# Token rows of two PEER tiles read from PSUM by VectorE's dots, in a two-layer diffusion backbone on one core

## Chip, cores and metric

The kernel runs on one core of one Trainium2 chip. The metric is the device time of one execution in microseconds, lower is better.

## The reference, cut to what matters

Two layers over 512 latent tokens of width 1024 (with 256 context tokens beside them in layer 0). Layer 0 mixes by neighbourhood attention, layer 1 by a Fourier transform. Behind each mixer stands the same feed-forward part (PEER), and it is the one that the change touches: each token chooses 16 of 16384 experts for each of 8 heads by product keys, takes the dot of its own row with the expert's row of `u_tab`, and adds up rows of `v_tab` weighted by gate times gelu of that dot.

```python
def block(xt):                     # xt: 128 tokens x 1024
    q = (xt @ w_query).reshape(t, PEER_HEADS, 2, PEER_HALF)
    s = jnp.einsum('thpk,pek->thpe', q, sub_keys).astype(jnp.float32)
    ...
    top_s, pos = lax.top_k(cand_s, PEER_TOPK)
    idx = jnp.take_along_axis(cand_i, pos, axis=-1)
    g = jax.nn.softmax(top_s, axis=-1).astype(xt.dtype)
    act = jax.nn.gelu(jnp.einsum('thkd,td->thk', u_tab[idx], xt), approximate=False)
    return jnp.einsum('thk,thkd->td', g * act, v_tab[idx])
```

## The kernel before, in words

Everything is float32. The 512 tokens are four tiles of 128, a token to a partition. A tile and a head make an item: 16 dots per token, 32 items per layer. The order of the items is written out by hand in `ORDER` (L45): items 0 to 23 mix tile 0, tile 2 and then tile 1, items 24 to 31 are tile 3. Tile 0's heads are items 0, 1, 3, 5, 6, 8, 9, 11; tile 1's are 12, 14, 15, 17, 18, 20, 22, 23; tile 2's are 2, 4, 7, 10, 13, 16, 19, 21.

**The u rows.** For step k of item n GpSimd issues one indirect DMA (`gather`, L634, called by `u_row_of`). It reads one column of the index tile `idx` in SBUF and fetches for each of the 128 tokens the 4 KB row of `peer_u` that the token has chosen, 512 KB in all, into one of a few buffers (`slots`, L90; six in turn in items 2 to 23). Before it issues, GpSimd waits until the dot that used this buffer last is done (`u_free`, L650).

**The dots.** VectorE's `dot(n, k)` (L1496) waits for the row (`u_in`), multiplies it in place by the tile's normed tokens `hx[t]` (128x1024 in SBUF) and sums along the row, in one custom instruction (L1508; in the profile CUSTOM_DVE_ANT_0 and a short DVE_READ_ACCUMULATOR2_ANT that writes the sum, in the rows of the program's order two ISA rows). Between the dots, after every fourth, VectorE does a quarter of the top-k choice for an item two ahead (`halves`, `other_halves`, `choose`, `other_choose`, L1511 to L1573; L1570 in the last is a multiply of two SBUF tensors, 128x512).

**The v rows.** The tiles take the second half in different ways. For tile 2, GpSimd gathers `peer_v` rows too, one at every second step from 5 steps behind an item of tile 2 on (`V_AT`, L66 to L70; three buffers), ScalarE makes a diagonal matrix of the gates (L1219), and TensorE adds the row in PSUM (L1003). Tiles 0 and 1 are "dense": their gates are spread by TensorE and ScalarE into two matrices over all 16384 experts (`one_hots_0`, `spread_0`, `keep_0` from item 14 on for tile 0; `one_hots`, `spread_1`, `keep_1` in items 24 and 25 for tile 1), and from item 25 or so on TensorE multiplies them by the whole value table, which SP loads in rows of 512 KB (L1076). Tile 3 gathers its v rows and VectorE adds them into PSUM (`add_row`, L1640: `acc` in PSUM, the row in SBUF).

**The other banks.** PSUM has eight banks of 128x512 words. Queries come in bank 2 (L870), turned queries in bank 3 (L879), for 15 chunks, the last at item 13; key scores in bank 4; turned tokens in 6 and 7 (L858, copied out by ScalarE at L1133, `turned_h`); `spread_0` uses 5 and 6 from item 14 on, `spread_1` 2 and 3 from item 24 on; tile 2's and 3's sums are in 0 and 1.

Each engine runs its own program in order. ScalarE's follows the same (n, k) steps: gelus, exps, diagonals, copies of queries and scores, one-hots. At (13, 0) it copies tile 3's tokens to where tile 0's were (L1317) and counts up `hx3_ok`, for which VectorE waits before item 24 (L1504).

Of the kernel before, what the change touches and what calls it, by code (L numbers as in the profile page):

```python
# [6 lines left out]
ALU = mybir.AluOpType  # L7
ACT = mybir.ActivationFunctionType
# [8 lines left out]
NT = SEQ // P  # L17
# [10 lines left out]
DEPTH = 2  # L28
# [4 lines left out]
TOPK = 16  # L33
# [11 lines left out]
ORDER = [(0, 0), (0, 1), (2, 0), (0, 2), (2, 1), (0, 3), (0, 4), (2, 2), (0, 5), (0, 6), (2, 3), (0, 7),  # L45
         (1, 0), (2, 4), (1, 1), (1, 2), (2, 5), (1, 3), (1, 4), (2, 6), (1, 5), (2, 7), (1, 6), (1, 7)]
N1 = len(ORDER)
ORDER = ORDER + [(3, h) for h in range(PH)]
# [14 lines left out]
NCHUNK = len(CHUNKS)  # L63
# [119 lines left out]
def build(nc, x, cT, ctx_in, normT, w_mod, bmodT, w_qkv, w_o, bias_in, w_fno, w_query, keysT,  # L183
          peer_u0, peer_u1, peer_v0, peer_v1, norm_fin, dft_ch, dft_pos, ident_in, iota_in, out):
    peer_u, peer_v = [peer_u0, peer_u1], [peer_v0, peer_v1]
    with ExitStack() as ctx:
# [3 lines left out]
        def sem(name):  # L190
            return ctx.enter_context(nc.semaphore(name))
# [50 lines left out]
        hx = [r5[:, 0:1024], r1[:, 6144:7168], r1[:, 9728:10752], r5[:, 0:1024]]  # L242
        hx3_first = r1[:, 4096:5120]
# [15 lines left out]
        u_row = [r3[:, 1024 * i:1024 * (i + 1)] for i in range(4)] + row[0:2] + [r1[:, 1024:2048], r3[:, 4096:5120], r3[:, 5120:6144]]  # L259
# [37 lines left out]
        ps = ctx.enter_context(nc.psum_tensor("ps", [P, 8, 512], F32))  # L297
# [67 lines left out]
        q_ok = sem("q_ok")  # L365
        qT_ps = sem("qT_ps")
        qT_ok = sem("qT_ok")
# [7 lines left out]
        hn_ok = sem("hn_ok")  # L375
        hT_ps = sem("hT_ps")
        hT_ok = sem("hT_ok")
        hx3_ok = [sem(f"hx3_ok{L}") for L in range(DEPTH)]
        gd_sub = sem("gd_sub")
        gd_exp = sem("gd_exp")  # L380
        gd_gel = sem("gd_gel")
# [56 lines left out]
        def gg_pre(n):  # L438
            return (gg_mem[1] if n >= N1 else gates2)[:, (n % 4) * TOPK:(n % 4 + 1) * TOPK]
# [3 lines left out]

        def gg_top(n):
            return gg_mem[n >= N1][:, 64 + (n % 4) * TOPK:64 + (n % 4 + 1) * TOPK]

        def out_of(l, i):
            return ps[:, JOB_BANK[l][i % 4], :]
# [634 lines left out]
        def _(act):  # L1083
            act.wait_ge(s_small, 16 * NSMALL)
            act.activation(silu[:], craw[:], ACT.Silu).then_inc(s_silu, 1)
            for L in range(DEPTH):
# [43 lines left out]
                def turned_h(i):  # L1130
                    act.wait_ge(hT_ps, NT * L + i + 1)
                    for a in range(2):
                        act.activation(hxT[TORD[i]][:, 4 * a:4 * a + 4, :], ps[:, 6 + a, :].rearrange("p (k n) -> p k n", k=4),  # L1133
                                       ACT.Copy).then_inc(hT_ok, 1)
# [47 lines left out]
                def take_queries(t, c4):  # L1182
                    act.wait_ge(q_ps, NCHUNK * L + CHUNK_NO[t, c4] + 1)
                    act.activation(q_sb, ps[:, 2, :], ACT.Copy).then_inc(q_ok, 1)

                def take_turned(t, c4):
                    act.wait_ge(qT_ps, NCHUNK * L + CHUNK_NO[t, c4] + 1)
                    act.activation(qT_sb, ps[:, 3, :].rearrange("p (a n) -> p a n", a=4), ACT.Copy).then_inc(qT_ok, 1)
# [8 lines left out]
                def chunk(t, c4):  # L1197
                    take_queries(t, c4)
                    take_turned(t, c4)
                    take_scores(t, c4)  # L1200

                def gate_exp(n):
                    t, h = ORDER[n]
                    act.wait_ge(idx_ok, NITEM * L + n + 1)
                    act.activation(gg_top(n), gg_top(n), ACT.Exp, bias=gneg[:, t * PH + h:t * PH + h + 1],
                                   accum_out=gsum[:, n % 4:n % 4 + 1])

                def gelu(n):
                    act.wait_ge(u_free, NROW * L + (n + 1) * TOPK)
                    act.activation(gg_pre(n), gg_pre(n), ACT.Gelu).then_inc(gel_ok, 1)  # L1210

                def make_diag(z):
                    act.wait_ge(w_ok, 2 * PH * L + z // TOPK + 1)
                    if z >= Z_LATE + 2:
                        act.wait_ge(v_pe, HK * L + z - 1)
                    elif z >= 4:
                        act.wait_ge(v_pe, HK * L + z - 3)
                    gate = gg_pre(ITEM[2, z // TOPK])[:, z % TOPK:z % TOPK + 1]
                    act.activation(diag_of(z), ident[:], ACT.Copy, scale=gate).then_inc(dg_in, 1)  # L1219

                def exps(t):
                    act.wait_ge(gd_sub, 2 * L + t + 1)
                    act.activation(gd_e[t], gd_e[t], ACT.Exp).then_inc(gd_exp, 1)

                def gelus(t):
                    act.wait_ge(u_free, NROW * L + (ITEM[t, PH - 1] + 1) * TOPK)
                    act.activation(gd_pre[t], gd_pre[t], ACT.Gelu).then_inc(gd_gel, 1)

                def take_gates(t, i, a0, a1):
                    act.wait_ge(tr_ps, 3 * L + i + 1)  # L1230
                    act.activation(tr[t][:, a0:a1, :], ps[:, 7, a0 * P:a1 * P].rearrange("p (a n) -> p a n", n=P),
                                   ACT.Copy).then_inc(tr_ok, 1)
# [69 lines left out]
                turned_h(2)  # L1302
                chunk(0, 1)
                turned_h(3)
                for n in range(NITEM + 1):
                    for k in range(TOPK):
                        if k == 0 and n and ORDER[n - 1][0] >= 2:
                            gelu(n - 1)
                        if k == 8 and n < NITEM and ORDER[n][0] >= 2:
                            gate_exp(n)  # L1310
                        if (n, k) == (10, 8):
                            exps(0)
                        if (n, k) == (12, 0):
                            gelus(0)
                        if (n, k) == (13, 0):
                            act.wait_ge(hn_ok, NT * L + NT)
                            act.activation(hx[3], hx3_first, ACT.Copy).then_inc(hx3_ok[L], 1)  # L1317
                        if (n, k) == (13, 8):
                            take_gates(0, 0, 0, 3)
                        if (n, k) == (22, 8):  # L1320
                            exps(1)
                        if (n, k) == (23, 14):
                            take_gates(1, 1, 0, 2)
                        if (n, k) == (N1, 0):
                            gelus(1)
                        if (n, k) in V_AT:
                            make_diag(V_AT[n, k])
                        if n in CHUNK_AT and k == 1:
                            take_queries(*CHUNK_AT[n])
                        if n in CHUNK_AT and k == 6:  # L1330
                            take_turned(*CHUNK_AT[n])
                        if n in CHUNK_AT and k == 11:
                            take_scores(*CHUNK_AT[n])
                        if (n, k) in W0_AT:
                            g = W0_AT[n, k]
                            one_hots_0(g)
                            if g:
                                keep_0(g - 1)
                            if g == NGRP - 1:
                                keep_0(g)  # L1340
                        for g in W1_AT.get((n, k), []):
                            if g % 2 == 0:
                                one_hots_1(g)
                            if g == 0:
                                take_gates(1, 2, 2, 3)
                            if g:
                                keep_1(g - 1)
                            if g == NGRP - 1:
                                keep_1(g)
                        for z in LATE_AT.get((n, k), []):  # L1350
                            make_diag(z)
                    if n == 28:
                        done_square(0, 2)
# [7 lines left out]
        def _(dve):  # L1361
# [3 lines left out]
            for L in range(DEPTH):  # L1365
# [130 lines left out]
                def dot(n, k):  # L1496
                    t, h = ORDER[n]
                    s = n * TOPK + k
                    if s == 0:
                        dve.wait_ge(hn_ok, NT * L + 1)  # L1500
                    if s == APART:
                        dve.wait_ge(hn_ok, NT * L + NT)
                    if s == N1 * TOPK:
                        dve.wait_ge(hx3_ok[L], 1)  # L1504
                    c = U_SLOT[s]
                    out = gd_pre[t][:, h * TOPK + k:h * TOPK + k + 1] if t < 2 else gg_pre(n)[:, k:k + 1]
                    dve.wait_ge(u_in[c], 16 * (U_USES[c] * L + U_NTH[s] + 1))
                    dve.tensor_tensor_reduce(u_row[c], u_row[c], hx[t], 1.0, 0.0, ALU.mult, ALU.add,  # L1508
                                             out).then_inc(u_free, 1)

                def halves(n):  # L1511
# [185 lines left out]
                else:  # L1697
# [9 lines left out]
                    for k in range(6):  # L1707
                        dot(0, k)
# [142 lines left out]
```

## Time and profile before

| | us |
|---|---|
| median of 3 runs | 3451.72 (3448.18 to 3473.21) |
| the profiled execution | 3443.12 |
| its span | 3440.9 |
| VectorE busy | 2480.2 (72%) |
| GpSimd busy | 1838.0 (53%) |
| TensorE busy | 2534.6 (74%) |
| ScalarE busy | 849.7 (25%) |
| DMA, mean over the span | 303 GB/s |

The span is cut by the slices of the page as follows: up to some 560 us layer 0's conditioning, projections and attention; to 1330 its items 0 to 23; to 1950 tile 3 and the dense product; then layer 1's mixer to 2060, its items 0 to 23 to 2830, and the same tail. Busy shares are means over stages that have different limits, so that 72% of VectorE or 53% of GpSimd over the span say little about any one of them. Times of single instructions are read best from the least, median and longest of a line, and what holds an engine from the waits of one stretch.

### The profile page before, as it was taken

What the parts mean: (1) busy time and instruction counts of PE and PEld (TensorE: products, weight loads), DVE (VectorE), ACT (ScalarE), POOL (GpSimd) and SP (SyncE); (2) the same over time, 40 slices, a digit from 0 to 9 for tenths busy, and PEclk for the clock granted to TensorE, in tenths of its full rate; (3) what the DMA queues carried; (4) which work ended last, traced back from release to release, by engine and by line L of the source; (5) the groups of instructions that cost most, each with busy time, mean ns of one, the idle gap of its engine ahead of it and who ended that gap; (6) DMA issues with size and microseconds to landing.
All of it is one profiled execution on the core that took longest, in us unless ns stands there. A gap on an engine that the chain in (4) does not pass through costs nothing.

```text
span 3440.9 us, 26983 instructions
## 1 busy us (share of the span) xinstructions
PE 2534.6 (74%) x7540; PEld 1287.9 (37%) x7540; DVE 2480.2 (72%) x5343; ACT 849.7 (25%) x2010; POOL 1838.0 (53%) x1659
## 2 busy tenths in 40 slices
PE   8999998476665525999998497676654419999992
PEld 3546684132222223544443243232222215444440
DVE  3564347878888897766666639888888996766767
ACT  2003341111135574400000211111155746000000
POOL 0001124777777775544544116777777765445454
PEclk9999999798887857999999698898887659999996
DMA  8662007899999987999999438999999987999997
GB/s 310 244 244 98 0 25 246 294 343 348 347 325 353 352 298 250 323 391 385 396 405 398 163 113 280 352 347 348 349 346 325 329 284 264 379 393 393 406 399 288
DMA packets 295941, 1044.12 MB, mean 303 GB/s; under 512 B 30336, under 2 KB 30720, under 8 KB 295424
## 3 DMA queue, kind: packets, MB, share of 16 engines
q0 software_dynamic: 231744, 847.35, 67.6%
q1 hardware_dynamic: 64064, 195.21, 14.8%
q8 instruction: 57, 0.93, 0.1%
q14 instruction: 76, 0.62, 0.0%
HBM read 1040.34 MB, written 2.10 MB: 303 GB/s over the span
## 4 chain that ended last, share of the span: by engine, by line
PE 29%; DMA 23%; POOL 22%; DVE 15%; issue 9%; ACT 1%; SPq 0%; DVEq 0%; ACTq 0%; POOLq 0%
POOL r L634 16%; DMA r<-peer_v,idx 12%; DMA r<-peer_u,idx 8%; POOL modb L634 6%; DVE r L1508 5%; PE ps L1076 5%; PE ps L1003 5%; PE ps L780 2%; PE ps L790 2%; PE ps L848 2%; PE ps L870 2%; DVE ps L1640 2%; DMA modb<-peer_v,idx 2%; PE ps L798 2%; PE ps L933 2%
## 5 line engine op out<-in xcount | busy, mean ns | idle before, releaser
L634 POOL DMA_INDIRECT r<-peer_u,idx x788 | 918.6, 1166 | 608.1 <-DVE r L1508 218.1
L1508 DVE CUSTOM_DVE_ANT_0 r<-r 128x1024 f32<-128x1024 f32 x788 | 950.6, 1224 | 349.3 <-DMA r<-peer_u,idx 343.8
L634 POOL DMA_INDIRECT r<-peer_v,idx x360 | 406.4, 1129 | 322.0 <-DVE ps L1640 213.3
L1076 PE MATMUL ps<-r 128*128 128x512 f32 x1152 | 507.1, 595 | 10.3 <-DMA r<-peer_v 10.3
L1003 PE MATMUL ps<-r 128*128 128x512 f32 x512 | 299.8, 717 | 214.5 <-DMA r<-peer_v,idx 188.3
L1076 PE MATMUL ps<-modb,r 128*128 128x512 f32 x896 | 395.0, 593 | 4.3 <-DMA modb<-peer_v 4.1
L1508 DVE CUSTOM_DVE_ANT_0 modb<-modb,r 128x1024 f32<-128x1024 f32 x236 | 285.4, 1226 | 65.1 <-DMA modb<-peer_u,idx 62.4
L1076 PEld LDWEIGHTS ps<-r 128*128 128x128 f32 x1152 | 219.5, 191 | 289.5 <-issue 274.3
L1640 DVE SCALAR_TENSOR_TENSOR ps<-r,ps 128x1024 f32<-128x1024 f32 x182 | 234.5, 1288 | 108.4 <-DMA r<-peer_v,idx 105.1
L634 POOL DMA_INDIRECT modb<-peer_u,idx x236 | 265.4, 1124 | 78.5 <-issue 69.3
L1003 PE MATMUL ps<-modb,r 128*128 128x512 f32 x256 | 157.0, 745 | 183.6 <-DMA modb<-peer_v,idx 168.7
L1013 PE MATMUL ps<-r 128*128 128x128 f32 x512 | 107.5, 378 | 233.6 <-ACT r L1250 233.6
L634 POOL DMA_INDIRECT modb<-peer_v,idx x152 | 180.3, 1186 | 134.9 <-DVE ps L1640 67.3
L1076 PEld LDWEIGHTS ps<-modb,r 128*128 128x128 f32 x896 | 169.4, 190 | 221.6 <-issue 207.2
L1003 PEld LDWEIGHTS ps<-r 128*128 128x128 f32 x512 | 99.5, 215 | 376.5 <-issue 324.2
L870 PE MATMUL ps<-r 128*128 128x512 f32 x512 | 235.4, 614 | 3.8 <-ACT r L1133 2.5
L1210 ACT ACTIVATE r<-r 128x16 f32<-128x16 f32 x16 | 3.4, 216 | 881.6 <-DVE r L1508 881.6
L1013 PEld LDWEIGHTS ps<-r 128*128 128x128 f32 x512 | 98.8, 281 | 262.8 <-ACT r L1250 243.4
L1245 ACT ACTIVATE r<-iota,r 128x128 f32<-128x128 f32 x512 | 155.6, 387 | 0.0
L1003 PEld LDWEIGHTS ps<-modb,r 128*128 128x128 f32 x256 | 51.3, 221 | 267.5 <-issue 190.4
L870 PEld LDWEIGHTS ps<-r 128*128 128x128 f32 x512 | 101.4, 201 | 128.9 <-issue 128.9
L605 POOL DMA_DIRECT2D r<-w_mod x20 | 17.9, 896 | 227.7 <-DVE modb L1410 183.7
(204 smaller groups left out, 3488.7 us busy)
## 6 DMA issues: line engine op xcount, KB each, us to landing
r<-peer_v SPq DMA_DIRECT2D x144, 512.0 KB, 6.8
modb<-peer_v SPq DMA_DIRECT2D x112, 512.0 KB, 6.8
r<-w_mod POOLq DMA_DIRECT2D x20, 2048.0 KB, 8.5
r<-w_query SPq DMA_DIRECT2D x8, 2048.0 KB, 13.2
r<-peer_u,idx POOLq DMA_INDIRECT x788, 6.2
r<-w_qkv SPq DMA_DIRECT2D x6, 2048.0 KB, 11.6
r<-w_mod SPq DMA_DIRECT2D x4, 2048.0 KB, 16.2
r<-bias_in SPq DMA_DIRECT2D x3, 2048.0 KB, 11.6
```

What stands on the lines that cost most here:

```text
L634: pool.indirect_dma_start(out=dst, out_offset=None, in_=table, in_offset=bass.IndirectOffsetOnAxis(ap=idx[:, t, col:col + 1], axis=0)).the ...
L780: ins = pe.matmul(dst[:, 0:width], w[:, k, blk * P:(blk + 1) * P], src[:, k, :], start=(k == 0), stop=(k == KD - 1))
L790: ins = pe.matmul(dst, lhs, w[:, k, :], start=(k == 0), stop=(k == KD - 1))
L798: ins = pe.matmul(dst, w[:, k, blk * P:(blk + 1) * P], hT[:, k, :], start=(k == 0), stop=(k == KD - 1))
L848: ins = pe.matmul(ps[:, OUT_BANK[L][t] + half, :], lhs(k), w_out(half, k), start=(k == 0), stop=(k == KD - 1))
L870: ins = pe.matmul(ps[:, 2, :], hxT[t][:, k, :], wq[:, c4, k, :], start=(k == 0), stop=(k == KD - 1))
L1003: ins = pe.matmul(ps[:, half, :], diag_of(z), v_row[c][:, half * BIG:(half + 1) * BIG], start=(z == 0), stop=(z == HK - 1), skip_group_che ...
L1013: ins = pe.matmul(ps[:, 5 + g % 2, :].rearrange("p (a q) -> p q a", q=4)[:, q, :], ab0[g % 2][:, 1, q, :], ab0[g % 2][:, 0, q, :], start=T ...
L1076: ins = pe.matmul(ps[:, 4 + 2 * i + half, :], w_sp[i][:, a, :], d_row[D_SLOT[a]][:, half * BIG:(half + 1) * BIG], start=(a == 0), stop=(a ...
L1245: ins = act.activation(ab[:, s, q, :], iota128[:], ACT.Abs, scale=-1.0, bias=tr[0][:, s, 4 * g + q:4 * g + q + 1])
L1508: dve.tensor_tensor_reduce(u_row[c], u_row[c], hx[t], 1.0, 0.0, ALU.mult, ALU.add, out).then_inc(u_free, 1)
L1640: dve.scalar_tensor_tensor(acc, v_row[c], gate, acc, ALU.mult, ALU.add).then_inc(v_dve, 1)
```

## The change

ScalarE copies the token rows of tile 0 into PSUM banks 5 and 6, once all four tiles of turned tokens are out of banks 6 and 7, and those of tile 1 into banks 2 and 3 at step (13, 12), when the last queries and turned queries are out of them. The dots of tile 0 from item 3 on and those of tile 1 from item 14 on take their second source from there: per layer 6 items and 7 items, 96 and 112 dots. Items 0 and 1, 12, and all of tiles 2 and 3 read SBUF as before. The semaphore `hx3_ok` becomes `hx_kept`, which counts all three copies: VectorE waits for 1 at item 3, for 3 at item 14 and for 2 at item 24.

```diff
@@ semaphores
-        hx3_ok = [sem(f"hx3_ok{L}") for L in range(DEPTH)]
+        hx_kept = [sem(f"hx_kept{L}") for L in range(DEPTH)]
@@ beside gg_top
+        HX_PS = [(3, ps[:, 5:7, :]), (14, ps[:, 2:4, :])]
+
+        def tokens_of(n):
+            t = ORDER[n][0]
+            if t < 2 and n >= HX_PS[t][0]:
+                return HX_PS[t][1].rearrange("p a n -> p (a n)")
+            return hx[t]
@@ ScalarE, behind turned_h(3)
+                def to_psum(t):
+                    if t == 0:
+                        act.wait_ge(hT_ok, 2 * NT * (L + 1))
+                    else:
+                        act.wait_ge(q_ok, NCHUNK * (L + 1))
+                        act.wait_ge(qT_ok, NCHUNK * (L + 1))
+                    act.activation(HX_PS[t][1], hx[t].rearrange("p (a n) -> p a n", a=2), ACT.Copy).then_inc(hx_kept[L], 1)
+
+                to_psum(0)
                 for n in range(NITEM + 1):
...
                             act.wait_ge(hn_ok, NT * L + NT)
-                            act.activation(hx[3], hx3_first, ACT.Copy).then_inc(hx3_ok[L], 1)
+                            act.activation(hx[3], hx3_first, ACT.Copy).then_inc(hx_kept[L], 1)
                         if (n, k) == (13, 8):
                             take_gates(0, 0, 0, 3)
+                        if (n, k) == (13, 12):
+                            to_psum(1)
@@ VectorE, dot(n, k)
                     if s == N1 * TOPK:
-                        dve.wait_ge(hx3_ok[L], 1)
+                        dve.wait_ge(hx_kept[L], 2)
                     c = U_SLOT[s]
                     out = gd_pre[t][:, h * TOPK + k:h * TOPK + k + 1] if t < 2 else gg_pre(n)[:, k:k + 1]
+                    if t < 2 and s == HX_PS[t][0] * TOPK:
+                        dve.wait_ge(hx_kept[L], 1 + 2 * t)
                     dve.wait_ge(u_in[c], 16 * (U_USES[c] * L + U_NTH[s] + 1))
-                    dve.tensor_tensor_reduce(u_row[c], u_row[c], hx[t], 1.0, 0.0, ALU.mult, ALU.add,
+                    dve.tensor_tensor_reduce(u_row[c], u_row[c], tokens_of(n), 1.0, 0.0, ALU.mult, ALU.add,
                                              out).then_inc(u_free, 1)
```

On VectorE nothing changes place. Here is the program's order on VectorE at the start of item 3 in layer 0, before the change: the last two rows of the choice for an item ahead, then the first dots of tile 0 that the change touches (names are tiles; `r` stands for the SBUF buffers r1, r2, r3 and r5, and `modb` holds two of the row buffers).

```order
L1571 TENSOR_REDUCE expert<-r 128x16
L1572 CAST idx<-expert 128x16
L1508 ISA r<-r 128x1024
L1508 ISA r 128x1
L1508 ISA r<-r 128x1024
L1508 ISA r 128x1
L1508 ISA modb,r<-modb,r 128x1024
```

And the same place on VectorE after it:

```order
L1593 TENSOR_REDUCE expert<-r 128x16
L1594 CAST idx<-expert 128x16
L1530 ISA r<-r,ps 128x1024
L1530 ISA r 128x1
L1530 ISA r<-r,ps 128x1024
L1530 ISA r 128x1
L1530 ISA modb,r<-modb,ps 128x1024
```

The rows stand where they stood; `ps`, the PSUM tile, has come in as a source. (The line numbers are shifted by the added lines, 8 above the ScalarE part and 22 in `dot`.)

On ScalarE two instructions come in per layer. At item 13 of layer 0 its order before is this: exponential for the gates, the turned gates (L1231), the last copy of key scores (L1194), gelu of item 13, the first one-hots.

```order
L1205 ACTIVATE r,gsum<-r,gneg 128x16
L1231 ACTIVATE r<-ps 128x384
L1194 ACTIVATE r<-ps 128x512
L1210 ACT_TABLE_LOAD
L1210 ACTIVATE bmod<-bmod 128x16
L1245 ACTIVATE r<-iota,r 128x128 x8
```

And the same place on ScalarE after it:

```order
L1213 ACTIVATE r,gsum<-r,gneg 128x16
L1239 ACTIVATE r<-ps 128x384
L1202 ACTIVATE r<-ps 128x512
L1320 ACTIVATE ps<-r 128x1024
L1218 ACT_TABLE_LOAD
L1218 ACTIVATE bmod<-bmod 128x16
L1253 ACTIVATE r<-iota,r 128x128 x8
```

The copy into banks 2 and 3 (L1320) has come in between the score copy and the gelu's table load. The other one stands in the same way behind the last two copies of turned tokens.

## Rows read from the trace of the kernel before

**Rows 1.** The page, groups: line, engine, op, tiles, count | busy, mean ns | idle

```profile
L634 POOL DMA_INDIRECT r<-peer_u,idx x788 | 918.6, 1166 | 608.1 <-DVE r L1508 218.1
```

**Rows 2.** Windows: items 3 to 19 of both layers, items 20 to 23 of layer 0

```profile
core 0: us, PE busy (x) PEld busy (x) DVE busy (x) ACT busy (x) POOL busy (x), PEclk, DMA share, GB/s
649.60:1211.60 562.00, 336.86 (x803) 149.58 (x803) 463.88 (x1144) 170.11 (x432) 434.99 (x367) 0.82 0.94 343
2155.40:2714.70 559.30, 329.02 (x803) 147.67 (x803) 463.88 (x1145) 170.17 (x432) 434.01 (x370) 0.83 0.95 346
1211.60:1330.20 118.60, 27.40 (x106) 23.46 (x106) 108.80 (x278) 75.09 (x191) 84.86 (x65) 0.50 0.84 287
```

**Rows 3.** Waits, 649.6 to 1211.6 us: who waited for whom, total, times, longest

```profile
POOL r L634 <- issue: 68.9, 226, 0.3
DVE r L1508 <- DMA r<-peer_u,idx: 55.9, 52, 2.7
```

**Rows 4.** Timeline, 711 to 719 us, VectorE, then GpSimd: start, duration

```profile
711.33 1.21 DVE L1508 CUSTOM_DVE_ANT_0 r<-r 128x1024 f32<-128x1024 f32 x1
...
716.93 0.69 DVE L1570 TENSOR_TENSOR r<-r,tab 128x512 f32<-128x512 f32 x1
...
711.38 1.97 POOL L634 DMA_INDIRECT modb<-peer_u,idx  x1 [0.30 <-issue]
...
717.12 1.32 POOL L634 DMA_INDIRECT r<-peer_u,idx  x1 [0.31 <-issue]
```

**Rows 5.** Timeline, 3386 to 3394 us, tile 3's sums

```profile
3388.12 1.29 DVE L1640 SCALAR_TENSOR_TENSOR ps<-modb,r,ps 128x1024 f32<-128x1024 f32 x1
3388.29 0.94 POOL L634 DMA_INDIRECT r<-peer_v,idx  x1 [0.76 <-DVE ps L1640]
...
3389.68 0.94 POOL L634 DMA_INDIRECT modb<-peer_v,idx  x1 [0.46 <-DVE ps L1640]
```

**Rows 6.** Single lines: duration least/median/longest in ns, first and last start

```profile
L634 POOL DMA_INDIRECT r<-peer_u,idx x788: 932/938/1991, 546.4 to 3377.6; - x197
...
L1508 DVE CUSTOM_DVE_ANT_0 r<-r x788: 1202/1224/1297, 556.4 to 3385.5; 128x1024 f32<-128x1024 f32 x197
...
L1485 DVE TENSOR_TENSOR xres<-xres,ps x8: 1220/1221/1223, 359.4 to 2070.5; 128x1024 f32<-128x1024 f32 x8
...
L1494 DVE TENSOR_TENSOR r<-r,modb x8: 1224/1224/1226, 518.8 to 2084.9; 128x1024 f32<-128x1024 f32 x8
...
L1640 DVE SCALAR_TENSOR_TENSOR ps<-r,ps x182: 1270/1289/1292, 1446.9 to 3425.9; 128x1024 f32<-128x1024 f32 x182
```

**Rows 7.** Windows of items 3, 5-6, 8-9, 11, 14-15, 17-18: L634, then all engines

```profile
649.60:682.00 32.40, 26.07 (x21) 0.71 0.93 326
...
1017.30:1084.00 66.70, 52.73 (x46) 0.77 0.95 352
...
sum 336.90, POOL 265.59; mean POOL 44.27
...
sum 339.00, POOL 265.99; mean POOL 44.33
...
sum 675.90, PE 413.52 PEld 178.24 DVE 545.62 ACT 221.33 POOL 531.58; mean PE 34.46 PEld 14.85 DVE 45.47 ACT 18.44 POOL 44.30
```

**Rows 8.** DMA, 649.6 to 1211.6 us, then 1640 to 1800 us; last number is us to landing

```profile
DMA packets 52917, 192.84 MB, mean 343 GB/s; under 512 B 5880, under 2 KB 5880, under 8 KB 52894
...
r<-peer_u,idx POOLq DMA_INDIRECT x181, 6.1
...
1640.00:1800.00 160.00, 160.00 (x374) 70.82 (x373) 110.09 (x189) 6.36 (x10) 82.20 (x79) 1.00 1.02 402
...
r<-peer_u,idx POOLq DMA_INDIRECT x40, 11.3
```

**Rows 9.** ScalarE: line L1317, then its timeline at item 13 of layer 0

```profile
L1317 ACT ACTIVATE r<-r x2: 1044/1044/1044, 981.3 to 2483.6; 128x1024 f32<-128x1024 f32 x2
...
1004.81 0.59 ACT L1194 ACTIVATE r<-ps 128x512 f32<-128x512 f32 x1
...
1014.85 0.21 ACT L1210 ACTIVATE bmod<-bmod 128x16 f32<-128x16 f32 x1 [8.15 <-DVE bmod L1508]
```

## Prediction

> **What bounds the kernel now.** I first read the page's groups: at the top stand the row gathers that GpSimd issues one by one (L634), 788 of them with a mean of 1166 ns [rows 1], beside the dots of VectorE (L1508) that they feed. There is one long stretch of them in each layer. I cut it with the view of windows at the starts of the 16-dot items: items 3 to 19 take 562.0 us in layer 0 and 559.3 us in layer 1, and items 20 to 23 of layer 0 another 118.6 us [rows 2]. In items 3 to 19 of layer 0 GpSimd is busy 434.99 us with 367 gathers. The waits say that it mostly waited for nothing but its own issue (the larger of two such groups: 68.9 us, 226 times, 0.305 us each), while VectorE waited for rows to land (the larger of two: 55.9 us, 52 times) [rows 3]. So 434.99 + 367 x 0.305 = 547 us of the 562 are GpSimd's own: the rate of issue is the bound there, and the remaining 15 us (2.7%) are its waits for free buffers. VectorE is busy 463.88 us of the 562, 83%, and the DMA engines carry 343 GB/s [rows 2]. In items 20 to 23 VectorE is busy 108.80 of 118.6 us [rows 2], and it is VectorE that bounds.
>
> **Why a gather lasts so long.** The durations of the gathers are 932/938/1991 ns (least, median, longest), those of the dots only 1202/1224/1297 [rows 6]. The timeline shows what stretches a gather: at 711.33 a dot begins and runs 1.21 us; the gather that begins at 711.38 lasts 1.97 us, which is the rest of the dot and then the 0.94 of an undisturbed gather [rows 4]. A gather that meets the pick's two-source multiply (L1570, 0.69 us) ends 0.94 us behind that one in the same way, 1.32 us in all [rows 4]. Where VectorE's second source lies in PSUM this does not happen: the gather at 3388.29 begins inside an L1640 (a row from SBUF, the sum from PSUM) that runs from 3388.12 to 3389.41, and lasts 0.94; so does the one at 3389.68 [rows 5]. So what holds a gather (it reads its indices from SBUF) is a VectorE instruction with two tensors from SBUF.
>
> The Trainium skill, SBUF — State Buffer, section "Who interferes with whom", holds that tensor_tensor takes only the read side of the pair of ports that the two engines share, and infers that making descriptors is therefore not stalled by it; by that sentence this kernel's gathers would not be held by the dots, there would be nothing to win, and the time would stay at 3443. The trace decides against that for these gathers: 1.97 us beside 0.94.
>
> **The change part by part.** (a) The dots of tile 0 from item 3 on (6 items, 96 dots a layer) and of tile 1 from item 14 on (7 items, 112 dots a layer) take their second source from PSUM: 416 dots of 1024. By rows 5 no gather is held by them any more. Ten of the 13 items lie in items 3 to 19 (six of tile 0; 14, 15, 17 and 18 of tile 1). These ten last 336.9 us in layer 0 and 339.0 in layer 1, in six windows each, and GpSimd is busy 265.59 and 265.99 us in them [rows 7]. By the lists of positions (L66 to L70) 160 u rows and 70 value rows are gathered there per layer, 460 in both; undisturbed they are 460 x 0.938 = 431.5 us, so 531.6 - 431.5 = 100 us is time in which a gather was held. Some 0.35 us for each of the 20 picks, 7 us, is L1570's and stays (1.32 - 0.94 = 0.38 in rows 4). The 93 us that are left are what the change takes off GpSimd where GpSimd bounds.
>
> (b) What is late next. With all 93 us gone the twenty items would take 675.9 - 93 = 583 us, 291 per layer. VectorE is busy 545.62 us in them, 273 per layer [rows 7], so it would be 94% busy: near, but not first. The DMA engines are: 230 rows of 128 x 4096 bytes are 120.6 MB, and the highest mean that I found over a long stretch is 402 GB/s, at 1640 to 1800 us, with the engines' share at 1.02 [rows 8]; that is 300 us per layer. Only six u rows can be ahead of VectorE, too few to move transfers from a dense item into the next. I take 300 us as the floor of the ten items, and add the 2.7% that the bound engine loses to waits for free buffers today: 308 us, against 338 now. That is 30 us per layer, 59 us in both. The ends: nothing lost beside the DMA floor gives 75 us, no DMA floor and no loss 93 us; a landing time that grows (first rival) leaves 15.
>
> (c) Items 20, 22 and 23, the other three changed ones, are bounded by VectorE, so I count nothing for them; gathers are held there too, but GpSimd has the time. If VectorE's waits there (118.6 - 108.8 = 10 us) went, it would be 20 us in both layers, the upper end.
>
> (d) The length of a dot. No row shows this instruction with a PSUM source. The nearest are the residual's add (L1485: xres from SBUF, the other source in PSUM, result in SBUF), 1221 ns at the median, beside the same add with both in SBUF (L1494), 1224; and L1640, which also writes PSUM, 1289 [rows 6]. So a dot changes by -3 (1221 - 1224) to +65 ns (1289 - 1224); I take 0, as L1485 has the operands that it gets. On VectorE's path are only the 48 changed dots per layer in items 20, 22, 23: 96 x 0.065 = 6 us at the upper end. The other 320 have cover, 337.9 - 272.8 = 65 us per layer over 160 dots, 0.41 us each now and 308 - 273 = 35 us, 0.22 each, after.
>
> The Trainium skill, VectorE: DVE Perf Modes, section on the TRN2 errata, gives a fixed part of 120 cycles with a PSUM source and 58 without. By it a dot would grow by 65 ns and the sum would lose 6 us, as by L1640's row; L1485's row does not show it.
>
> (e) The two copies on ScalarE, per layer. The nearest row is L1317, the same 128x1024 from SBUF, 1044 ns [rows 9]. The first stands behind the last copy of turned tokens, well ahead of item 3. The second stands at item 13, behind the score copy of 1004.81 that lasts 0.59 us; ScalarE then loads a table and idles 8.15 us for the dots of item 13, until 1014.85 [rows 9], and VectorE, which newly waits there, begins item 14 at 1017.3, where its window begins [rows 7]. The wait is met some 10 us ahead; cost 0, and 2 us for the four copies if all cover were gone. Were it late, the dots of item 14, the buffers that they free and GpSimd's next gathers would all stand behind it. SP's and GpSimd's queues keep their order and their waits. The wait before item 24 counts to 2 where it waited for 1, for the same copy.
>
> Sum: 3443.1 (span 3440.9 and 2.2 around it) - 59 = 3384 us, -1.7%. The median of the runs shown is 3451.7; by the same share it becomes 3392, which is the forecast.
>
> **The rivals.**
> 1. The landing time takes it back. VectorE waits for landings today at a median of 6.1 us; where the DMA engines are full it is 11.3 [rows 8]. A buffer's round is then 11.3 + 1.2 (dot) us for six rows, 2.1 us a row, 33.3 us for an item of 16, against 33.8 now: next to no gain in the changed items. Against it: full engines are needed for that, and the 192.84 MB of items 3 to 19 [rows 8] over 562 - 30 = 532 us are 362 GB/s, well under 402. At a landing of 9 or 10 us for part of the items it gives back 45 of the 59 us: 15 saved, 3437 by the median.
> 2. The dots hold the gathers all the same. L1508 is not L1640: it is a custom instruction, and it may hold the port whatever its sources are. Then nothing moves but four hidden copies: 3452. For it speaks only that no row has this form; against it that L1570 and L1508, of different kinds, hold alike, and L1640 does not.
> 3. The other side: the custom instruction reads PSUM slowly. Let a dot grow by d. Twenty items then cost VectorE 27.3 + 16d us against 33.8 now, and 96 dots stand open: 20 x (16d - 6.5) + 96d. That is zero at d = 0.31 us, from which on the change loses. At d = 0.5 us it is +78 us: 3530. Every two-source row with a PSUM operand stays within 1220 to 1292 ns, which speaks against it.
>
> **How the numbers follow.** The forecast has 0.74, rival 1 has 0.13, rival 2 has 0.08, rival 3 has 0.05. The forecast's own range is from 93 + 20 = 113 us saved to half of my value, 30: 3339 to 3422 by the median. Its lower end needs a VectorE without a single wait, so I begin at 3355. To leave out no more than two in ten rival 1 must be in: 3355 to 3437. One per cent, 34 us, is about what a measurement of this kernel can tell from no change. Faster by over that: nearly all of the forecast's 0.74 and a small part of rival 1, 0.75. Within: the rest of rival 1 and rival 2, 0.20. Slower: rival 3, 0.05.
>
> **What would show it.** Right: gathers that begin in a dot of the changed items last 0.94 us; items 3 to 19 take some 530 us in place of 562 and 559; the dots of the changed items stay at 1.22; VectorE's waits for landings shrink and GpSimd's waits for dots grow; landings rise above 6.1 us; items 20 to 23 keep 117 us. Items of tile 2 keep their length. Wrong: held gathers in changed items (rival 2), landings near 10 us with VectorE waiting as long as now (rival 1), dots over 1.3 us (rival 3), or a VectorE wait at the start of item 3 or 14.

## The result and the profile after

| | before | after |
|---|---|---|
| median, us | 3452.7 (3448.2 to 3473.2, 4 runs) | 3351.0 (3343.0 to 3352.9, 4 runs) |
| ratio, 95% interval | | 0.9687 [0.9661, 0.9713] |
| profiled execution, us | 3443.12 | 3352.93 |
| its span, us | 3440.9 | 3351.1 |

The kernel is 3.1% faster. The forecast was 3392 us with a range from 3355 to 3437: the right side, and the right place for most of it, but too small a gain: the result lies 4 us outside the range.

The first things to look at are the gathers and the dots. These are the lines of both in the changed kernel (gathers at L642, dots at L1530), by least, median and longest duration in ns, and two lines of the page's groups.

```profile
L642 POOL DMA_INDIRECT r<-peer_u,idx x788 | 858.4, 1089 | 614.6 <-DVE r L1530 235.0
...
L1530 DVE CUSTOM_DVE_ANT_0 r<-r,ps 128x1024 f32<-128x1024 f32 x264 | 314.2, 1216 | 57.9 <-DMA r<-peer_u,idx 55.1
...
L1530 DVE CUSTOM_DVE_ANT_0 r<-r x524: 1202/1224/1296, 555.1 to 3296.6; 128x1024 f32<-128x1024 f32 x175
L1530 DVE CUSTOM_DVE_ANT_0 r<-r,ps x264: 1199/1217/1223, 648.0 to 2734.4; 128x1024 f32<-128x1024 f32 x132
...
L1530 DVE CUSTOM_DVE_ANT_0 modb<-modb,ps x152: 1200/1220/1223, 650.3 to 2732.1; 128x1024 f32<-128x1024 f32 x152
```

The mean of the largest group of gathers went from 1166 ns [rows 1] to 1089, and the 416 dots that read `ps` take no longer than the others; their longest is 1223 ns where that of the others is 1296. In the trace of the changed kernel 352 gathers begin inside a dot that reads `ps`, and the longest of them takes 0.96 us; 323 begin inside a dot that still reads SBUF, and 271 of these take more than 1.0 us, up to 1.99. The timeline of item 5 of layer 0 shows the two side by side in the changed kernel:

```profile
728.81 0.94 POOL L642 DMA_INDIRECT modb<-peer_v,idx  x1 [5.46 <-PE ps L1011]
...
728.98 1.22 DVE L1530 CUSTOM_DVE_ANT_0 r<-r,ps 128x1024 f32<-128x1024 f32 x1
...
730.06 0.94 POOL L642 DMA_INDIRECT r<-peer_u,idx  x1 [0.30 <-issue]
...
730.12 1.22 DVE L1530 CUSTOM_DVE_ANT_0 r<-r,ps 128x1024 f32<-128x1024 f32 x1
...
731.30 0.94 POOL L642 DMA_INDIRECT r<-peer_u,idx  x1 [0.30 <-issue]
732.55 0.94 POOL L642 DMA_INDIRECT r<-peer_v,idx  x1 [0.30 <-issue]
```

A gather that runs beside such a dot lasts 0.94 us, where in rows 4 it lasted 1.97, and one follows the other every 1.24 us. In the first line GpSimd had waited 5.46 us for TensorE; in items 5 and 6 of the kernel before no such wait was longer than 2.0 us. The experiments come back to it.

The stretches, cut at the starts of the same items, answer to rows 2 (columns as there). The first four are the changed kernel's, items 3 to 19 and 20 to 23 of layer 0, then of layer 1; the last is the kernel before, items 20 to 23 of layer 1, which the rows ahead of the prediction did not show.

```profile
648.00:1171.80 523.80, 308.93 (x803) 141.24 (x803) 461.19 (x1145) 170.96 (x433) 386.47 (x368) 0.86 0.97 369
...
1171.80:1284.00 112.20, 27.38 (x106) 23.45 (x106) 107.84 (x278) 75.03 (x191) 67.94 (x65) 0.50 0.87 306
...
2105.80:2627.40 521.60, 315.75 (x803) 143.81 (x803) 460.47 (x1145) 170.88 (x433) 385.13 (x368) 0.85 0.98 370
...
2627.40:2739.70 112.30, 27.39 (x106) 23.45 (x106) 107.77 (x278) 75.03 (x191) 67.96 (x65) 0.50 0.86 305
```

```profile
2714.70:2831.20 116.50, 27.41 (x106) 23.48 (x106) 108.72 (x278) 75.04 (x191) 82.97 (x64) 0.50 0.84 290
```

And the sum over the twelve windows of the ten changed items of 3 to 19 answers to the last line of rows 7:

```profile
sum 620.40, PE 381.40 PEld 169.69 DVE 541.50 ACT 221.07 POOL 454.36; mean PE 31.78 PEld 14.14 DVE 45.12 ACT 18.42 POOL 37.86
```

So the 89.8 us between the two spans are these. The twenty changed items of 3 to 19: 675.9 to 620.4, 55.5 us. The fourteen others of the same stretches, which are not changed: 1121.3 - 675.9 = 445.4 to 1045.4 - 620.4 = 425.0, 20.4 us. Items 20 to 23: 118.6 + 116.5 to 112.2 + 112.3, 10.6 us. Everything else: 3.3 us. GpSimd's busy time in the twenty items fell from 531.58 to 454.36 us, although more gathers begin in their windows: 481 where it was 456. In both stretches together VectorE is now 88% busy (921.66 of 1045.4 us). Its own busy time fell by 6.1 us there and by 1.9 in items 20 to 23; the rest of the gain is waiting that is gone.

The 25 gathers came out of the unchanged items. These are the sums over the twelve windows of tile 2's items 4, 7, 10, 13, 16 and 19 in both layers, first of the kernel before, then of the changed one:

```profile
sum 373.60, PE 199.75 PEld 96.28 DVE 324.01 ACT 108.84 POOL 283.22; mean PE 16.65 PEld 8.02 DVE 27.00 ACT 9.07 POOL 23.60
```

```profile
sum 354.20, PE 192.69 PEld 93.02 DVE 322.16 ACT 110.66 POOL 263.69; mean PE 16.06 PEld 7.75 DVE 26.85 ACT 9.22 POOL 21.97
```

Their dots hold gathers as before: the time above 0.94 us per gather adds up to 65.5 us before and 64.1 after. But 232 gathers began in these windows before and 211 do after, because more of them are already done: at the start of such an item GpSimd had finished 3.75 row gathers more than VectorE had done dots, on average, and now 4.5.

### The profile page after: what moved, and what is told of

Same layout as the page of the kernel before. It is cut to its first block, busy times and chain, and to the rows that moved or that the text cites. A ratio compares the mean times of both kernels' runs of the same rounds, so it can differ in the third digit from the quotient of the medians.

```text
span 3351.1 us, 26993 instructions
## 1 busy us (share of the span) xinstructions
PE 2489.7 (74%) x7540; PEld 1272.8 (38%) x7540; DVE 2472.4 (74%) x5343; ACT 853.4 (25%) x2014; POOL 1716.6 (51%) x1659
## 4 chain that ended last, share of the span: by engine, by line
DMA 27%; DVE 24%; PE 23%; POOL 15%; issue 8%; ACT 1%; SPq 0%; DVEq 0%; ACTq 0%; POOLq 0%
DMA r<-peer_u,idx 13%; POOL r L642 11%; DMA r<-peer_v,idx 10%; DVE r L1530 9%; POOL modb L642 5%; PE ps L1011 4%; DVE modb L1530 3%; PE ps L856 3%; PE ps L788 2%; PE ps L798 2%; DVE ps L1662 2%; DMA modb<-peer_v,idx 2%; PE ps L878 2%; PE ps L806 2%; PE ps L941 2%
## 5 line engine op out<-in xcount | busy, mean ns | idle before, releaser
L642 POOL DMA_INDIRECT r<-peer_u,idx x788 | 858.4, 1089 | 614.6 <-DVE r L1530 235.0
L1530 DVE CUSTOM_DVE_ANT_0 r<-r 128x1024 f32<-128x1024 f32 x524 | 632.8, 1224 | 245.5 <-DMA r<-peer_u,idx 241.9
L642 POOL DMA_INDIRECT r<-peer_v,idx x360 | 377.3, 1048 | 333.3 <-DVE ps L1662 210.9
L1084 PE MATMUL ps<-r 128*128 128x512 f32 x1152 | 507.0, 595 | 9.3 <-DMA r<-peer_v 9.3
L1011 PE MATMUL ps<-r 128*128 128x512 f32 x512 | 284.0, 685 | 199.4 <-DMA r<-peer_v,idx 168.2
L1084 PE MATMUL ps<-modb,r 128*128 128x512 f32 x896 | 395.4, 593 | 3.8 <-DMA modb<-peer_v 3.7
L1530 DVE CUSTOM_DVE_ANT_0 r<-r,ps 128x1024 f32<-128x1024 f32 x264 | 314.2, 1216 | 57.9 <-DMA r<-peer_u,idx 55.1
L1084 PEld LDWEIGHTS ps<-r 128*128 128x128 f32 x1152 | 219.3, 191 | 288.6 <-issue 273.4
L642 POOL DMA_INDIRECT modb<-peer_u,idx x236 | 250.2, 1060 | 90.1 <-issue 59.3
L1011 PE MATMUL ps<-modb,r 128*128 128x512 f32 x256 | 138.0, 665 | 166.7 <-DMA modb<-peer_v,idx 150.9
L642 POOL DMA_INDIRECT modb<-peer_v,idx x152 | 163.2, 1074 | 138.8 <-DVE ps L1662 65.7
L878 PE MATMUL ps<-r 128*128 128x512 f32 x512 | 230.4, 604 | 3.8 <-ACT r L1141 2.5
L1011 PEld LDWEIGHTS ps<-r 128*128 128x128 f32 x512 | 97.1, 209 | 349.1 <-issue 296.1
L1530 DVE CUSTOM_DVE_ANT_0 modb<-modb,ps 128x1024 f32<-128x1024 f32 x152 | 181.5, 1218 | 16.2 <-DMA modb<-peer_u,idx 13.9
L1021 PEld LDWEIGHTS ps<-r 128*128 128x128 f32 x512 | 94.4, 271 | 255.5 <-ACT r L1258 240.9
L878 PEld LDWEIGHTS ps<-r 128*128 128x128 f32 x512 | 98.7, 196 | 123.6 <-issue 123.6
L1011 PEld LDWEIGHTS ps<-modb,r 128*128 128x128 f32 x256 | 47.7, 206 | 243.0 <-issue 202.9
```

The costliest lines, as they stand in the source:

```text
L642: pool.indirect_dma_start(out=dst, out_offset=None, in_=table, in_offset=bass.IndirectOffsetOnAxis(ap=idx[:, t, col:col + 1], axis=0)).the ...
L878: ins = pe.matmul(ps[:, 2, :], hxT[t][:, k, :], wq[:, c4, k, :], start=(k == 0), stop=(k == KD - 1))
L1011: ins = pe.matmul(ps[:, half, :], diag_of(z), v_row[c][:, half * BIG:(half + 1) * BIG], start=(z == 0), stop=(z == HK - 1), skip_group_che ...
L1021: ins = pe.matmul(ps[:, 5 + g % 2, :].rearrange("p (a q) -> p q a", q=4)[:, q, :], ab0[g % 2][:, 1, q, :], ab0[g % 2][:, 0, q, :], start=T ...
L1084: ins = pe.matmul(ps[:, 4 + 2 * i + half, :], w_sp[i][:, a, :], d_row[D_SLOT[a]][:, half * BIG:(half + 1) * BIG], start=(a == 0), stop=(a ...
L1530: dve.tensor_tensor_reduce(u_row[c], u_row[c], tokens_of(n), 1.0, 0.0, ALU.mult, ALU.add, out).then_inc(u_free, 1)
```

## The experiments

All ratios are against the kernel before, run on the same chip in the same series. The edits show the lines that matter (`...` stands for lines left out, and the text says what they do). All start from the changed kernel, except split_before, which starts from the kernel before.

**copies_only.** The copies and the waits stay, the dots read SBUF.

```diff
             if t < 2 and n >= HX_PS[t][0]:
-                return HX_PS[t][1].rearrange("p a n -> p (a n)")
+                return hx[t]
```

> Both copies into PSUM and all three waits stay, but every dot reads its tokens from SBUF as before. Theory 'held gathers' (the time comes from gathers that a dot with two SBUF sources no longer holds): no gain, ratio to the kernel before 0.998 to 1.002, held gathers in the changed items as before (mean 1.165 us). Rival 'moved order' (the copies and waits shift ScalarE or VectorE to a better rhythm): part of the 3.1% is seen here, ratio under 0.995.

Measured: 3457.2 us, ratio 1.0007 [0.9985, 1.0028]. The order of the work with its four copies brings nothing; the gain hangs on where the dots read. Its stretches, items 3 to 19 and 20 to 23 of layer 0, then items 3 to 19 of layer 1 (the profiled execution took 3478.4 us, above its median):

```profile
652.55:1221.72 569.17, 333.35 (x803) 149.20 (x803) 463.02 (x1144) 171.00 (x433) 444.12 (x368) 0.82 0.94 339
1221.72:1340.08 118.36, 27.42 (x106) 23.48 (x106) 108.75 (x277) 75.10 (x191) 84.08 (x65) 0.50 0.85 289
2165.30:2745.25 579.95, 337.96 (x803) 149.77 (x803) 463.86 (x1144) 171.29 (x433) 456.74 (x368) 0.82 0.93 333
```

The second thing to see is how much this stretch varies while gathers are held: 569 and 580 us here, 562 and 559 in rows 2. GpSimd's busy time varies with it, 444.12 and 456.74 beside 434.99 and 434.01 in rows 2: how many gathers meet a dot is not the same in each execution.

**tile0_only and tile1_only.** Each half alone.

```diff
-            if t < 2 and n >= HX_PS[t][0]:
+            if t == 0 and n >= HX_PS[t][0]:
```

> Tile 0's dots from item 3 on read PSUM, tile 1's read SBUF. Theory 'held gathers': items 3 to 11 fall to what they last in the changed kernel (some 15 to 18 us less per layer), among them items 4, 7 and 10 of tile 2, which are not changed, because GpSimd enters them with its buffers filled; items 13 to 23 stay as before; in all 35 to 45 us saved, ratio 0.987 to 0.990. Rival 'unchanged items gain for another reason': items 13, 16 and 19 fall too.

The other has `t == 1` in the same place.

> The other half alone: items 14 to 23 fall as in the changed kernel, with the unchanged 16, 19 and 21 among them, items 3 to 12 stay; 45 to 60 us saved, ratio 0.983 to 0.987. Both halves together should give the sum of the two. If the gain were limited by something that both share (a DMA ceiling), the halves would add up to more than the whole.

Measured: 0.9858 [0.983, 0.9886] for tile 0 and 0.985 [0.9825, 0.9875] for tile 1. The halves, 1.42% and 1.50%, make 2.9% together; the whole is 3.1%, the same within the intervals. Layer 0's windows of items 3 to 11, 12 to 19 and 20 to 23, first of the kernel before, then with tile 0 alone, then with tile 1 alone:

```profile
649.56:949.11 299.55, 192.64 (x424) 80.09 (x424) 245.16 (x605) 40.38 (x95) 229.93 (x197) 0.85 0.95 345
949.11:1211.62 262.51, 144.22 (x379) 69.49 (x379) 218.78 (x542) 129.75 (x337) 205.06 (x170) 0.78 0.94 341
```

```profile
651.61:931.85 280.24, 178.75 (x424) 75.65 (x424) 242.97 (x605) 40.39 (x95) 202.94 (x200) 0.90 0.97 371
931.85:1195.03 263.18, 145.75 (x379) 70.70 (x379) 218.64 (x541) 130.90 (x338) 204.50 (x169) 0.77 0.94 340
1195.03:1312.68 117.65, 27.41 (x106) 23.47 (x106) 108.72 (x277) 75.09 (x191) 84.42 (x65) 0.50 0.85 289
```

```profile
649.54:953.07 303.53, 193.28 (x424) 78.95 (x424) 245.31 (x605) 40.38 (x95) 235.84 (x198) 0.84 0.95 341
953.07:1195.27 242.20, 132.01 (x379) 64.66 (x379) 216.92 (x542) 130.61 (x338) 183.28 (x171) 0.84 0.98 371
1195.27:1307.40 112.13, 27.42 (x106) 23.49 (x106) 107.83 (x278) 75.05 (x191) 67.48 (x64) 0.50 0.87 304
```

Each half works where its items stand, and outside them only little is seen. Tile 0's takes items 3 to 11 from 299.6 to 280.2 us and leaves the other 262.5 and 118.6 at 263.2 and 117.7; tile 1's does the reverse. The stretch holds unchanged items of tile 2 too. Cut at the starts of their dots in both layers, items 4, 7 and 10 last 193.8 us before, 182.9 with tile 0 alone and 191.7 with tile 1 alone; items 13, 16 and 19 last 179.9, 181.6 and 170.5. So an unchanged item gains between changed neighbours (10.9 us with tile 0, 9.4 with tile 1) and elsewhere by some 2 us at most, since GpSimd enters it further ahead. With tile 0 alone it has finished 4.3 gathers more than VectorE has done dots at the start of items 4, 7 and 10 (3.7 before), with tile 1 alone 4.8 at the start of items 13, 16 and 19 (3.8 before).

**tile1_from20.** Only items 20, 22 and 23 read PSUM.

```diff
-            if t < 2 and n >= HX_PS[t][0]:
+            if t == 1 and n >= 20:
```

> Only items 20, 22 and 23 read PSUM, where VectorE is 92% busy. Theory A, the step of the prediction (GpSimd has time there, nothing to gain): ratio 0.999 to 1.001. Theory B (held gathers make rows late there too, and a dot that shares no port with a gather is 3 to 10 ns shorter): items 20 to 23 lose 3 to 6 us per layer, ratio 0.997 to 0.998. If all of the 5 us per layer that these items gained came from GpSimd entering item 20 further ahead, nothing is seen here.

Measured: 0.9963 [0.9939, 0.9987], and its windows, items 3 to 19 and 20 to 23 of layer 0, then the waits in the latter, beside the kernel before's:

```profile
652.22:1215.89 563.67, 330.69 (x803) 149.95 (x803) 463.69 (x1144) 171.13 (x433) 444.92 (x368) 0.82 0.95 343
1215.89:1328.20 112.31, 27.42 (x106) 23.48 (x106) 107.90 (x278) 75.08 (x191) 68.47 (x65) 0.50 0.86 306
...
DVE r L1530 <- DMA r<-peer_u,idx: 2.4, 2, 1.7
```

```profile
DVE r L1508 <- DMA r<-peer_u,idx: 7.7, 6, 2.5
```

This decides against the prediction's step (c). Items 20 to 23 fall to 112.3 us, the same as in the full change, with everything ahead of them as before: theory B, and not GpSimd's lead. Against the 118.6 us before that is 6.3 us. VectorE's busy time is 0.9 of it (108.80 to 107.90; the dots, 48 of 64 now from PSUM, are 0.4 of that), and the rest is waits: those for landings, in the group shown, went from 7.7 to 2.4 us. That a held gather makes one row late although GpSimd has time on the whole is how I read it; what was measured is that the waits go with the holds.

**tile2_late.** Tile 2's dots of items 16, 19 and 21 read PSUM too.

```diff
-        HX_PS = [(3, ps[:, 5:7, :]), (14, ps[:, 2:4, :])]
+        HX_PS = [(3, ps[:, 5:7, :]), (14, ps[:, 2:4, :]), (16, ps[:, 4:6, :])]
...
+                            to_psum(2)
```

`tokens_of` and VectorE's wait take `t < 3` in place of `t < 2`, and the copy waits for the last key scores. Beside it the spread of tile 0 goes to banks 6 and 7 and the turned gates of tile 1 to bank 4.

> The changed kernel, and tile 2's dots of items 16, 19 and 21 read PSUM too (banks 4 and 5; the spread of tile 0 moves to banks 6 and 7, tile 1's turned gates to bank 4). 48 more dots per layer. Theory 'held gathers': the 18 us per layer of gathers held there go, but VectorE is already 95% busy in these items (27.1 of 28.3 us), so only what GpSimd gains ahead for items 17, 18 and 20 counts: 2 to 8 us in both layers, ratio 0.966 to 0.969 against the kernel before. Rival 'every held microsecond counts': 36 us, ratio 0.958.

Measured: 0.969 [0.9663, 0.9717], the same as the change alone, and the rival's 0.958 is out. Items 12 to 19 last 239.7 and 241.5 us in the two layers, where the changed kernel has 243.6 and 241.8. In items 16, 19 and 21 themselves, both layers together, GpSimd's busy time fell from 125.2 to 95.0 us and their length only from 166.0 to 164.3: VectorE, which bounds them, was idle for just 6.4 us, and that is now 5.1.

**tile3_psum.** Tile 3's dots from item 26 on read PSUM.

```diff
+            if n >= 26:
+                return ps[:, 2:4, :].rearrange("p a n -> p (a n)")
...
-                for i, t in ((1, 0), (2, 1), (3, 3)):
+                for i, t in ((0, 2), (1, 0), (2, 1), (3, 3)):
```

ScalarE copies tile 3's tokens into banks 2 and 3 at step (25, 12), VectorE waits for it before item 26, and one of ScalarE's squares for the next norm, which stood behind item 28, moves behind the last item; the run does not part this move from the rest.

> The changed kernel, and tile 3's dots from item 26 on read PSUM banks 2 and 3 (a copy at step (25, 12); the first square of the next norm moves behind the last item). 96 more dots per layer, some 22 us of held gathers per layer. Theory 'a held gather costs only where GpSimd's issue is the bound': the DMA engines are full there and TensorE's dense product ends last, so within 3 us of the changed kernel, ratio 0.968 to 0.970. Rival 'every held microsecond counts': 40 us less, ratio 0.957.

Measured: 0.9686 [0.9651, 0.972]. The sums of the two windows from item 24's start to the next layer's item 0, and to the end, first of the changed kernel, then of this one:

```profile
sum 1338.20, PE 1180.61 PEld 558.56 DVE 899.13 ACT 197.79 POOL 606.88; mean PE 590.31 PEld 279.28 DVE 449.57 ACT 98.89 POOL 303.44
```

```profile
sum 1336.71, PE 1181.46 PEld 559.76 DVE 898.68 ACT 199.61 POOL 559.99; mean PE 590.73 PEld 279.88 DVE 449.34 ACT 99.81 POOL 279.99
```

GpSimd is freed of 46.9 us of busy time, about what the change took off it in items 3 to 19 of one layer (434.99 to 386.47 us), and the two stretches are 1.5 us shorter. A held gather costs only where somebody waits for it.

**split_queries.** TensorE's 7 us of query matmuls in two halves of four steps each, so that a value row stands between them.

```diff
-                            queries(*CHUNK_AT[n])
+                            queries(*CHUNK_AT[n], parts=(0,))
+                        if n in CHUNK_AT and k == 3:
+                            queries(*CHUNK_AT[n], parts=(1,))
...
-                        if n in CHUNK_AT and k == 1:
+                        if n in CHUNK_AT and k == 4:
                             take_queries(*CHUNK_AT[n])
```

> The changed kernel, and TensorE's 7 us of query matmuls at step 1 of an item cut in two, the second half behind the value row of step 3; ScalarE takes them at step 4. Theory 'the new wait is the ring of three value buffers': GpSimd's 18.8 us per layer of waits for TensorE in items 3 to 19 fall by half or more and items 5, 6, 12 and 15 get shorter; 8 to 25 us saved beyond the changed kernel, ratio 0.962 to 0.966. Rival 'DMA ceiling' (dense items are bound by what the DMA engines carry): no gain, landings go up instead, ratio 0.968 to 0.970.

Measured: 3337.9 us, 0.9639 [0.961, 0.9668]. GpSimd's waits for TensorE in items 3 to 19 of layer 0, the changed kernel's and then this one's (total, times, longest):

```profile
POOL r L642 <- PE ps L1011: 12.7, 5, 4.3
...
POOL modb L642 <- PE ps L1011: 6.1, 3, 5.5
```

```profile
POOL modb L642 <- PE ps L1014: 3.3, 2, 2.9
POOL r L642 <- PE ps L1014: 2.8, 5, 1.6
```

18.8 us of waits become 6.1, and items 3 to 19 take 515.3 and 510.4 us where the changed kernel has 523.8 and 521.6. GpSimd's next value buffer came free late because its row stood in TensorE's queue behind the queries. This is TensorE in item 5 of the changed kernel (queries at L878, value rows at L1011), just ahead of the gather at 728.81 that had waited 5.46 us:

```profile
718.55 7.03 PE L878 MATMUL ps<-r 128*128 128x512 f32 x16
726.55 1.98 PE L1011 MATMUL ps<-modb,r 128*128 128x512 f32 x4 [0.97 <-ACT r L1227]
```

Items 5 and 6 of layer 0, 70.4 us in the changed kernel at 366 GB/s, take 64.7 here:

```profile
713.60:778.30 64.70, 48.16 (x122) 20.18 (x120) 54.20 (x136) 8.22 (x22) 47.11 (x49) 1.00 1.00 388
```

**split_before.** The same cut in the kernel before.

> The kernel before, all dots from SBUF, with the same cut of the query matmuls as in split_queries. Theory 'the value-buffer wait became a bound only when the held gathers were gone': GpSimd waits 12 us per layer for TensorE there today, hidden in part behind its own issue, so 3 to 10 us saved, ratio 0.997 to 0.999. Rival 'the query matmuls were always in the way': the same 13 us as on the changed kernel, ratio 0.996 or less.

Measured: 0.9952 [0.9936, 0.9969]. The first theory falls: the cut brings 0.5% here and 0.5% on the changed kernel, so within the intervals as much without the change as with it, and the queries stood in the way all along. GpSimd's waits for TensorE in items 3 to 19 fell from 12.0 and 9.9 us to 6.7 and 7.0. But its profiled execution does not show where the 18 us go (items 3 to 19 take 566.1 and 561.4 us, in the middle of what this stretch takes while gathers are held), so the place stays open.

**both_more.** tile2_late and split_queries together.

> tile2_late and split_queries together. If both act, GpSimd runs further ahead and VectorE is the bound throughout items 3 to 19 (27.2 us an item, 462 us against 522 now): 15 to 40 us less than the changed kernel, ratio 0.957 to 0.964. If value buffers are not what limits dense items, no better than tile2_late.

Measured: 3336.9 us, 0.9641 [0.9609, 0.9674], the same as split_queries alone (3337.9). It is 14 us less than the changed kernel, at the low end of what was expected or just under it, and tile2_late has no part in it.

**split_four.** The queries in quarters, at steps 1, 3, 5 and 7, turned at 9 and scored at 13.

> The changed kernel with the query matmuls cut in four (steps 1, 3, 5, 7; turned at 9, scored at 13). 6.1 us of waits for TensorE are left per layer in split_queries; if they are still worth something, 2 to 8 us less than split_queries, ratio to the kernel before 0.961 to 0.963; if VectorE's own order of picks bounds now, the same as split_queries within 3 us.

Measured: 3329.5 us, 0.9625 [0.9605, 0.9645], the fastest kernel here; its interval overlaps with that of split_queries, so the step between the two is not certain. Items 3 to 11 of both layers:

```profile
650.44:918.98 268.54, 175.52 (x432) 74.01 (x432) 242.47 (x605) 42.35 (x98) 200.42 (x197) 0.92 1.00 386
2094.40:2363.94 269.54, 178.97 (x432) 75.40 (x432) 243.12 (x605) 42.77 (x99) 201.23 (x199) 0.90 1.00 386
```

The DMA share is 1.00 at 386 GB/s and VectorE is 90% busy: what is left for both is small in these items.

## Why the prediction was right and where it failed

**The bound and the mechanism: right.** GpSimd's issue bounded items 3 to 19, and a dot with two SBUF sources held gathers. copies_only takes the reading place alone away and loses all of the gain; the halves each work on their own items. One reading of rows 4 was wrong, though no term hangs on it: the gather at 711.38 ends at 713.35, which is 0.81 us behind the dot (711.33 + 1.21 = 712.54) and not 0.94, and the one at 717.12 ends 0.82 behind L1570.

**Step (a), the held time: right.** 93 us were to come off GpSimd in the twenty items. Its busy time fell by 77 us (531.58 to 454.36), but with 481 gathers in the windows in place of 456. The mean of these gathers is 1.166 us before and 0.949 after, and what they last above 0.94 us adds up to 104 us before and 6 after.

**Step (b), the twenty changed items: nearly right in size.** 59 us forecast (by its own terms, 675.9 - 616, it is 60), 55.5 measured; 308 us a layer forecast, 310 measured. Items 8 and 9 of layer 0 run at the rate that the floor was taken from, items 5 and 6 do not:

```profile
811.30:871.40 60.10, 31.59 (x68) 12.12 (x68) 54.53 (x137) 6.43 (x17) 45.31 (x49) 0.89 1.02 404
```

```profile
712.30:782.70 70.40, 51.96 (x121) 22.49 (x120) 54.22 (x135) 8.22 (x22) 46.36 (x49) 0.93 0.95 366
```

Items 8 and 9 run at 404 GB/s (the floor had 402), and the other changed items except 5 and 6 at 383 to 401. Items 5 and 6 take 70.4 us, only 2.7 less than before, because of the wait for TensorE, which the prediction left out; split_queries has them at 64.7. So part of the agreement is luck: in split_queries, with most of that wait gone, the twenty items take 608 us, 68 less than before.

**"Items of tile 2 keep their length": wrong, 20 us.** This is the first step that failed. I gave each item its own sum, and the reason stands in step (b): "Only six u rows can be ahead of VectorE, too few to move transfers from a dense item into the next." Six buffers are enough to move the issue: 25 gathers more begin in the changed items and 25 fewer in the unchanged ones, which GpSimd enters 4.5 rows ahead in place of 3.75. Tile 2's twelve items took 354.2 us in place of 373.6, and the two of item 12 the other 1.0. The halves show that it hangs on changed neighbours.

**Step (c), "I count nothing" for items 20 to 23: wrong, 10.6 us.** This is the second. I read a 92% busy VectorE as the bound and put the 8% in which it waited at nothing. The 20 us that I gave as the upper end did hold it; the central value was the error, as tile1_from20 shows.

**Step (d), the dot's length: right to take 0, just under its range.** Medians of 1217 and 1220 ns, 7 and 4 less than the 1224 of the kernel before, where -3 to +65 was given. The Trainium skill's 62 cycles more for a PSUM source (VectorE: DVE Perf Modes, the TRN2 errata) do not show in this instruction.

**Step (e), copies and waits: right.** The four copies took 1.03 us each, and VectorE does not wait at the start of item 3 or 14 in either layer; copies_only is at 1.0007.

**The base.** I turned the 59 us into a median by the profiled execution's share. That execution, 3443.1 us, lay at the low end of the kernel before: in the first series of experiments 23 runs of it had a median of 3458.0 (3440.6 to 3477.3). The two profiled executions differ by 90.2 us, the medians by 101.7. By the steps above 59 - 3.5 + 20.4 + 10.6 + 3.3 = 89.8 between the spans; the rest up to 101.7 is that the profiled execution lay 9.6 us below its kernel's median before and 1.9 above it after.

**The rivals.** Landings rose from 6.1 to 6.6 us at the median, not to 9 or more, so the first did not come. The second (dots hold all the same) and the third (slow PSUM reads) are ruled out by the lines at the head of this part.

## What to carry to other kernels

When GpSimd issues gathers one after the other, look at the least and the longest duration of a gather: if the longest is more by nearly a whole VectorE instruction (1.05 us here, beside dots of 1.22), one tensor source in PSUM in place of SBUF frees it, but this pays only where GpSimd or the rows it fetches are waited for (416 dots brought 3.1%, 96 more per layer in a stage bound elsewhere nothing). Between stages that a ring of buffers couples, a gain in one item runs on into its unchanged neighbours, since the issuing engine enters them further ahead; estimate over the whole stretch and not item by item, and count the waits of an engine that is 92% busy. And before a forecast is set on one profiled execution, see where in the spread of the runs it lies.

## What the runs showed of the hardware

How long a gather is held follows from the dot alone. In the kernel before 469 gathers begin inside a dot and take over 1.0 us; every one of them ends 0.81 to 0.82 us behind that dot's end.

The hold goes the other way too, but little and seldom. The 28 dots of 1.256 us or more in the kernel before, up to 1.297, all have a gather that begins within 0.042 us behind their start and is over in 0.94 us: here the dot is made longer, by up to 0.07 us against the median of 1.224, and the gather is not held. A dot that begins later in a gather is not made to wait for its end: 397 dots of the kernel before begin inside a gather that lasts up to 1.00 us, and their median is 1.225 us. Dots with their second source in PSUM never pass 1.223.

The time of the kernel before also varies: 3440.6 to 3477.3 us in 23 runs, while GpSimd's busy time in one stretch was 434 us in its own profiled execution and up to 457 in that of copies_only, whose dots hold gathers in the same way. Whether the changed kernel varies less, four runs (3343.0 to 3352.9) do not show.
